# Three residual-plus-norm seams of a transformer kernel: token halves on TensorE, the norm on three engines

**Profile.** One profiled execution on the slowest core, in us unless ns is written; L12 is line 12 of the kernel. 1 busy time (PEld: TensorE's weight loads), 2 busy tenths in 40 slices (PEclk: granted clock), 3 DMA queues, 4 the chain that ended last, 5 costly groups with the idle time before them and its releaser, 6 DMA issues.

```text
span 3539.1 us, 42654 instructions
## 1 busy us (share of the span) xinstructions
PE 3446.3 (97%) x15818; PEld 2815.7 (80%) x15818; DVE 1951.7 (55%) x2300; ACT 1619.9 (46%) x2068; POOL 285.7 (8%) x402
## 2 busy tenths in 40 slices
PE   8999999999999999999999999999989999999998
PEld 7788878888888787777878878888878778888886
DVE  4544475555555755566675545566534745555555
ACT  4544444444444355454444444455545644444443
POOL 0000000000000000002480003000460000000000
PEclk9999999999999999999999999999999999999999
DMA  7555566566556565456556547656544455556553
GB/s 230 167 170 175 178 186 189 180 192 194 183 187 198 156 185 153 128 177 175 184 176 198 188 154 228 198 178 184 167 143 140 152 175 187 188 189 189 189 188 122
DMA packets 335043, 630.09 MB, mean 178 GB/s; under 512 B 33228, under 2 KB 35504, under 8 KB 333376
## 3 DMA queue, kind: packets, MB, share of 16 engines
q1 hardware_dynamic: 330416, 611.59, 55.6%
q0 software_dynamic: 4496, 16.73, 1.6%
HBM read 624.86 MB, written 2.33 MB: 177 GB/s over the span
## 4 chain that ended last, share of the span: by engine, by line
PE 92%; POOL 3%; DVE 3%; ACT 1%; issue 1%; DMA 0%; SPq 0%; ACTq 0%; DVEq 0%
PE psum L257 28%; PE psum L259 27%; PE psum L258 27%; PE psum L311 3%; PE psum L471 1%; PE psum L473 1%; PE psum L472 1%; POOL big L1100 1%; POOL scratch L1102 1%; POOL scratch L1101 1%; DVE weights_lo L219 1%; PE psum L741 0%; ACT weights_hi L212 0%; PE psum L2683 0%; DVE x L1760 0%
## 5 line engine op out<-in xcount | busy, mean ns | idle before, releaser
L219 DVE TENSOR_TENSOR weights_lo<-weights_raw,weights_hi 128x1024 fp32r<-128x1024 f32 x1155 | 1429.1, 1250 | 1219.3 <-ACT weights_hi L212 1218.2
L212 ACT CAST weights_hi<-weights_raw 128x1024 fp32r<-128x1024 f32 x1155 | 1210.1, 1050 | 1710.1 <-PE psum L259 1688.6
L257 PE MATMUL psum<-weights_hi,act_hi 128*128 128x512 f32 x3112 | 1238.6, 398 | 10.2 <-DVE weights_lo L219 5.8
L259 PE MATMUL psum<-weights_hi,act_lo 128*128 128x512 f32 x3112 | 1216.2, 391 | 0.0
L258 PE MATMUL psum<-weights_lo,act_hi 128*128 128x512 f32 x3112 | 1214.4, 390 | 0.0
L257 PEld LDWEIGHTS psum<-weights_hi,act_hi 128*128 128x128 f32 x3112 | 586.0, 188 | 135.6 <-issue 16.4
L259 PEld LDWEIGHTS psum<-weights_hi,act_lo 128*128 128x128 f32 x3112 | 585.2, 188 | 125.5
L258 PEld LDWEIGHTS psum<-weights_lo,act_hi 128*128 128x128 f32 x3112 | 586.5, 188 | 115.5
L257 PE MATMUL psum<-weights_hi,hid_hi 128*128 128x512 f32 x1336 | 530.4, 397 | 3.3 <-DVE weights_lo L219 2.0
L259 PE MATMUL psum<-weights_hi,hid_lo 128*128 128x512 f32 x1336 | 520.8, 390 | 0.0
L258 PE MATMUL psum<-weights_lo,hid_hi 128*128 128x512 f32 x1336 | 520.6, 390 | 0.0
(11 more groups left out here) (389 smaller groups left out, 1750.5 us busy)
## 6 DMA issues: line engine op xcount, KB each, us to landing
weights_raw<-in_ffn_wgu SPq DMA_DIRECT2D x352, 512.0 KB, 4.3
weights_raw<-in_w_ff SPq DMA_DIRECT2D x256, 512.0 KB, 3.9
weights_raw<-in_ffn_wd SPq DMA_DIRECT2D x176, 512.0 KB, 3.8
weights_raw<-in_even_w_in SPq DMA_DIRECT2D x120, 512.0 KB, 3.6
weights_raw<-in_odd_w_in SPq DMA_DIRECT2D x64, 512.0 KB, 3.7
weights_raw<-in_w_in SPq DMA_DIRECT2D x64, 512.0 KB, 3.6
weights_raw<-in_odd_w_o SPq DMA_DIRECT2D x32, 512.0 KB, 3.8
weights_raw<-in_w_out SPq DMA_DIRECT2D x32, 512.0 KB, 3.8
```

The source lines that it names most:

```text
L212: nc.scalar.copy(w_hi[:, u % SPLIT_SLOTS, :size], raw[:, u % RAW_SLOTS, :size]).then_inc(hi_ready, 1)
L219: nc.vector.tensor_tensor(w_lo[:, u % SPLIT_SLOTS, :size], raw[:, u % RAW_SLOTS, :size], w_hi[:, u % SPLIT_SLOTS, :size].bitcast(F32), ALU ...
L257: nc.tensor.matmul(o, ah, wh, start=(k + j == 0), stop=False)
L259: last = nc.tensor.matmul(o, al, wh, start=False, stop=(k + j == kts - 1))
```

**Starting point.**

| what | value |
|---|---|
| median of 3 runs | 3538.91 us (3538.85 to 3539.88) |
| the profiled execution: its own time, its span | 3540.97 us, 3539.1 us |
| mean granted TensorE clock | 0.989 |
| TensorE matmul busy | 3446.3 us (97%) |
| VectorE, ScalarE, GpSimd busy | 1951.7 us (55%), 1619.9 us (46%), 285.7 us (8%) |
| chain that ended last: TensorE, GpSimd, VectorE, ScalarE | 92%, 3%, 3%, 1% |
| split of one unit: ScalarE, VectorE | 1050 ns, 1250 ns |

**Reference program.**

```python
# first block: 2 layers, x is (1, 256, 2048) float32
for l in range(DEPTH):
    h = mixer_even(...) if l % 2 == 0 else mixer_odd(...)      # ends with  o @ w_o
    x = layer_norm(DEEPNORM_ALPHA * x + h, ln1_g[l], ln1_b[l])
    x = layer_norm(DEEPNORM_ALPHA * x + swiglu(x, ffn_wgu[l], ffn_wd[l]), ln2_g[l], ln2_b[l])
# second block: rmsnorm, mixer, rmsnorm, feed-forward (not touched)

def layer_norm(x, g, b, eps=1e-5):
    mu = jnp.mean(xf, -1, keepdims=True)
    var = jnp.mean(jnp.square(xf - mu), -1, keepdims=True)
    return (xf - mu) * lax.rsqrt(var + eps) * g + b
```

**Patch.** At the three seams the last four units of the residual are done for token tile 0 first and then for token tile 1, and the first four units of the lead block likewise. VectorE adds, takes statistics and norms per token tile, and norms only the first column quarter itself, in the old form (subtract the mean and multiply by g; multiply by 1/std and add b). For the other three quarters ScalarE computes x·rstd − mean·rstd in place and GpSimd then multiplies by g and adds b, six pieces of 128 x 512 for each norm. Transposes of the first two quarters are batches of one token tile and four column tiles; the last four batches are as before. The fourth norm keeps its form.

```diff
-    def wait_normed(eng, n):
-
-        eng.wait_ge(ready("x_quarter"), 4 * n)
+    def halves_mm(pe, c, kts, hi, lo, n):
+
+        u0, b0, per = c.n["unit"], c.n["block"], kts // 2
+        for m in range(TT):
+            for i in range(4):
+                b, k, s = b0 + i // per, 2 * (i % per), (u0 + i) % SPLIT_SLOTS
+                if m == 0:
+                    if k == 0:
+                        pe.wait_ge(acc_free[b % 2], c.freed(b - 2))
+                    pe.wait_ge(lo_ready, u0 + i + 1)
+                elif i == 3:
+                    half_turn(pe, c, n, 0, 0)
+                for j in range(2):
+                    wh, wl = (w[:, s, j * BLK:(j + 1) * BLK] for w in (w_hi, w_lo))
+                    ah, al = (a[:, k + j, m * P:(m + 1) * P] for a in (hi, lo))
+                    o = psum[:, 2 * (b % 2) + m, :]
+                    nc.tensor.matmul(o, ah, wh, start=(k + j == 0), stop=False)
+                    nc.tensor.matmul(o, ah, wl, start=False, stop=False)
+                    last = nc.tensor.matmul(o, al, wh, start=False, stop=(k + j == kts - 1))
+                if m == 1:
+                    last.then_inc(w_used, 1)
+                elif k == kts - 2:
+                    last.then_inc(half_done, 1)
+        c.n["unit"] += 4
+        c.n["block"] += 4 // per
+
+    REST = [(0, 1), (0, 2), (0, 3), (1, 1), (1, 2), (1, 3)]
+
+    def normed(eng, n, m, q):
+
+        if q == 0:
+            eng.wait_ge(ready("x_first"), 2 * (n - 1) + m + 1)
+        else:
+            eng.wait_ge(ready("x_rest"), 6 * (n - 1) + REST.index((m, q)) + 1)
+
+    def half_turn(pe, c, n, m, q):
+
+        normed(pe, n, m, q)
+        turn(pe, c, [x[:, m, (4 * q + j) * P:(4 * q + j + 1) * P] for j in range(4)])
+
+    def half_hi(act, c, m, q):
+
+        act.wait_ge(turned, c.now("turn", 1))
+        t = c.n["turn"]
+        nc.scalar.copy(aT_hi[:, 4 * q:4 * q + 4, m * P:(m + 1) * P],
+                       psum[:, 4 + t % 2, :].rearrange("p (k t) -> p k t", k=4)).then_inc(turn_hi, 1)
+        c.n["turn"] += 1
+        c.n["split_turn"] += 1
+
+    def half_lo(dve, c, m, q):
+
+        dve.wait_ge(turn_hi, c.now("split_turn", 1))
+        t = c.n["turn"]
+        nc.vector.tensor_tensor(aT_lo[:, 4 * q:4 * q + 4, m * P:(m + 1) * P],
+                                psum[:, 4 + t % 2, :].rearrange("p (k t) -> p k t", k=4),
+                                aT_hi[:, 4 * q:4 * q + 4, m * P:(m + 1) * P].bitcast(F32),
+                                ALU.subtract).then_inc(turn_free[t % 2], 1)
+        c.n["turn"] += 1
+        c.n["split_turn"] += 1
+
+    def normed_lead_mm(pe, c, n):
+
+        u0, b, t0 = c.n["unit"], c.n["block"], c.n["turn"] - 1
+        turn_a, turn_c, turn_b, turn_d = (t0 + k for k in range(4))
+
+        def products(u, ms):
+            s = (u0 + u) % SPLIT_SLOTS
+            pe.wait_ge(lo_ready, u0 + u + 1)
+            for j in range(2):
+                wh, wl = (w[:, s, j * BLK:(j + 1) * BLK] for w in (w_hi, w_lo))
+                for m in ms:
+                    ah, al = (a[:, 2 * u + j, m * P:(m + 1) * P] for a in (aT_hi, aT_lo))
+                    o = psum[:, 2 * (b % 2) + m, :]
+                    nc.tensor.matmul(o, ah, wh, start=(u + j == 0), stop=False)
+                    nc.tensor.matmul(o, ah, wl, start=False, stop=False)
+                    last = nc.tensor.matmul(o, al, wh, start=False, stop=(2 * u + j == KT_D - 1))
+            if TT - 1 in ms:
+                last.then_inc(w_used, 1)
+
+        def pair_turn(u):
+            normed(pe, n, 1, u // 2)
+            turn(pe, c, [x[:, m, (2 * u + j) * P:(2 * u + j + 1) * P] for j in range(2) for m in range(TT)])
+
+        pe.wait_ge(acc_free[b % 2], c.freed(b - 2))
+        turn_stands(pe, turn_a)
+        products(0, (0,))
+        half_turn(pe, c, n, 0, 1)
+        products(1, (0,))
+        turn_stands(pe, turn_c)
+        products(2, (0,))
+        half_turn(pe, c, n, 1, 0)
+        products(3, (0,))
+        half_turn(pe, c, n, 1, 1)
+        turn_stands(pe, turn_b)
+        products(0, (1,))
+        products(1, (1,))
+        pair_turn(4)
+        turn_stands(pe, turn_d)
+        products(2, (1,))
+        pair_turn(5)
+        products(3, (1,))
+        for u in range(4, LEAD):
+            if u + 2 < LEAD:
+                pair_turn(u + 2)
+            turn_stands(pe, t0 + u)
+            products(u, (0, 1))
+        c.n["unit"] += LEAD
+        c.n["block"] += 1
...
+        def norm_rest(n):
+
+            g, b = ln_vec[n - 1]
+            pool.wait_ge(ready(f"vec{n - 1}"), 32)
+            for i, (m, q) in enumerate(REST):
+                col = slice(q * BLK, (q + 1) * BLK)
+                pool.wait_ge(ready("x_scaled"), 6 * (n - 1) + i + 1)
+                pool_link(pc, nc.gpsimd.tensor_tensor(x[:, m, col], x[:, m, col], g[:, col], ALU.mult))
+                nc.gpsimd.tensor_tensor(x[:, m, col], x[:, m, col], b[:, col], ALU.add).then_inc(ready("x_rest"), 1)
+            for m in range(TT):
+                normed(pool, n, m, 0)
+                normed(pool, n, m, 3)
+
...
-        def layer_norm(n):
-            if upto > n:
-                lead_early(unit_hi, act, c)
-            act.wait_ge(ready("ln_stats"), n)
-            A_(rstd, mean_var[:, :, 1], ACT.Sqrt, bias=eps).then_inc(ready("ln_std"), 1)
-            if upto > n and n < 4:
-                lead_hi(act, c)
+        def normed_lead(n):
+
+            def std(m):
+                act.wait_ge(ready("half_stats"), 2 * (n - 1) + m + 1)
+                A_(rstd[:, m:m + 1], mean_var[:, m, 1:2], ACT.Sqrt, bias=eps).then_inc(ready("half_std"), 1)
+
+            def scaled(m, q):
+                if q == 1:
+                    act.wait_ge(ready("half_scale"), 2 * (n - 1) + m + 1)
+                col = slice(q * BLK, (q + 1) * BLK)
+                A_(x[:, m, col], x[:, m, col], ACT.Identity, scale=rstd[:, m:m + 1],
+                   bias=shift[:, m:m + 1]).then_inc(ready("x_scaled"), 1)
+
+            std(0)
+            unit_hi(act, c, UNIT)
+            scaled(0, 1)
+            unit_hi(act, c, UNIT)
+            half_hi(act, c, 0, 0)
+            unit_hi(act, c, UNIT)
+            scaled(0, 2)
+            half_hi(act, c, 0, 1)
+            unit_hi(act, c, UNIT)
+            scaled(0, 3)
+            std(1)
+            scaled(1, 1)
+            half_hi(act, c, 1, 0)
+            scaled(1, 2)
+            scaled(1, 3)
+            half_hi(act, c, 1, 1)
+            for u in range(4, LEAD):
+                unit_hi(act, c, UNIT)
+                turn_take_hi(act, c, aT_hi[:, 2 * u:2 * u + 2, :].rearrange("p k t -> p (k t)"))
+            c.end = c.n["unit"]
+            c.n["block"] += 1
...
-        def residual(kts, n, scale=ALPHA):
-
-            outs = outs_beside(kts, lambda end, b, j: with_stats(add_out(end, b, x, j, scale), b, j))
+        def residual(kts, n):
+
+            outs_beside(kts, lambda end, b, j: with_stats(add_out(end, b, x, j), b, j))
             for j in range(4):
                 block_split(unit_lo, dve, c, kts, BLK)
-            if upto > n:
-                lead_early(unit_lo, dve, c)
-            for _, out_ in outs:
-                out_()
+            c.stage(None)
+            normed_lead(kts, n)
+
+        def normed_lead(kts, n):
+
+            per = kts // 2
+            nb = 4 // per
+            u0, b0 = c.n["unit"], c.n["block"] - nb
+            g, shift_by = ln_vec[n - 1]
+            first = slice(0, BLK)
+
+            def added(m, i):
+                col = slice((4 - nb + i) * BLK, (5 - nb + i) * BLK)
+                return TENS(x[:, m, col], x[:, m, col], psum[:, 2 * ((b0 + i) % 2) + m, :], ALU.add)
+
+            def second_half(i):
+                dve.wait_ge(w_used, u0 - 4 + per * (i + 1))
+                added(1, i).then_inc(acc_free[(b0 + i) % 2], 1)
+
+            def stats_of(m, i):
+                j = 4 - nb + i
+                return V.bn_stats(stats[:, m, :, :].rearrange("p c s -> p (c s)")[:, 6 * j:6 * j + 6],
+                                  x[:, m, j * BLK:(j + 1) * BLK])
+
+            def aggregate(m):
+                V.bn_aggr(mean_var[:, m, :], stats[:, m, :, :].rearrange("p c s -> p (c s)")).then_inc(ready("half_stats"), 1)
+                dve.wait_ge(ready("half_stats"), 2 * (n - 1) + m + 1)
+
+            def norm_first(m):
+                link(STT(out=x[:, m, first], in0=x[:, m, first], scalar=mean_var[:, m, 0:1], in1=g[:, first],
+                         op0=ALU.subtract, op1=ALU.mult))
+                dve.wait_ge(ready("half_std"), 2 * (n - 1) + m + 1)
+                link(V.reciprocal(rstd[:, m:m + 1], rstd[:, m:m + 1]))
+                TS(shift[:, m:m + 1], mean_var[:, m, 0:1], rstd[:, m:m + 1], -1.0, ALU.mult, ALU.mult).then_inc(ready("half_scale"), 1)
+                STT(out=x[:, m, first], in0=x[:, m, first], scalar=rstd[:, m:m + 1], in1=shift_by[:, first],
+                    op0=ALU.mult, op1=ALU.add).then_inc(ready("x_first"), 1)
+
+            for i in range(nb):
```

(89 more changed lines are left out.)

**Outcome.** About level: a run takes 0.16% less time than it did.

The changed kernel took 3534.61 us (median of 22 runs) beside 3540.42 us for the kernel before in as many: a ratio of 0.9984, 95% interval 0.9978 to 0.9989. That is 5.8 us faster; a gain of 12.6 us had been forecast. One of the 22 runs of the changed kernel was slow (4325.72 us, mean granted clock 0.749) and is not in the ratio. The profiled execution of after spans 3533.0 us, that of before 3539.1 us.

The account below looks back on a forecast made before the run. TensorE was taken to bound the kernel, idle or slowed at three seams. Each seam would lose about 5.3 us in place of 9.5, so three gain 12.6 us: 3526 us, between 3516 and 3539.

Parts of the forecast that it names:

- a seam loses about 9.5 us, 28 us in all, and no more can be won: Three seams: 7.7 us TensorE idle plus 1.8 us slowed transposes and matmuls in each; their 28 us cap the gain.
- VectorE's chain for the first token tile ends 4.8 us after the first half, and the first transposes wait 0.7 us: Seam start: VectorE's steps of about 0.7 us end 4.8 us after the first half, making first transposes 0.7 us late.
- the later waits are 0.5, 0.4, 2.3 and 0.6 us: Later in each seam: TensorE waits for VectorE's splits, transposed batches and second-tile norm; with the first wait 4.5 us.
- no wait is long enough for the clock to fall: In the seams: none of the forecast waits, 4.5 us in all, was expected to lower TensorE's clock.
- GpSimd costs 3.2 us a piece and comes 0.8 us late with the fourth: GpSimd's norm pieces: about 1.5 us per plain operation, 3.2 us a piece; second tile's second quarter 0.8 us late.
- the slow case, 4.5 us a piece: Seams: slow GpSimd makes TensorE wait 5.6, later 1.8 us; clock falls, 13 us lost each, 3549 us; slower: chance 0.13.
- two slow times: GpSimd's 128 x 512 operations in the earlier profile, 1.78 and 2.16 us; with links 4.5 us a piece.

**Why the prediction missed by half.**

The main cause: the work given to GpSimd slows VectorE, which is the engine that TensorE waits for in the seams (a seam is the stretch from the first of the last 48 residual matmuls to the last matmul of the lead block). With GpSimd's operations cut to 8 of 512 columns, so that g and b are left out for the other 504, and nothing else changed, the kernel took 3521.5 us (0.9945 of before) where the full change took 3534.6 (0.9984). With GpSimd multiplying in full and adding b on 8 columns only, it took 3527.2. So GpSimd's load cost about 13 us, more than twice what the change gained, and nearly all of it by way of VectorE: in the seams TensorE waited for GpSimd itself only once, for 0.6 us. The time lies inside the forecast range of 3516 to 3539 us, but the gain, 5.8 us, is less than half of the 12.6 us forecast.

- *That a seam loses about 9.5 us, 28 us in all, and no more can be won*: consistent. In the kernel with hardly any GpSimd work the first seam took 40.9 us, 3.3 us of it waits, with the granted clock at 1.00 throughout. Without waits it would thus take about 37.6 us, so before it lost 9.3 us of 46.9. The changed kernel still loses 9.4 us there, where 5.3 had been forecast. The kernel with hardly any GpSimd work gained 19.4 us in all.
- *That VectorE's chain for the first token tile ends 4.8 us after the first half, and the first transposes wait 0.7 us*: too long. In the first seam the chain took 3.6 us (464.83 to 468.44 us), and that wait did not come. Another did, 0.93 us in the first two seams: a token half goes through a block's matmuls in half the time, so the second block's accumulator is wanted before VectorE has emptied it. In the third seam, where one block is four units long, it is absent.
- *That the later waits are 0.5, 0.4, 2.3 and 0.6 us*: this is the step that failed. In the first seam they were 1.16, 0.96, 2.35 and 1.55 us. The estimate took VectorE's steps at the durations that they have with GpSimd quiet. Beside GpSimd the split of a unit (taking the low part of 128 x 1024 weights) took 1.70 to 2.28 us instead of 1.22, the norm's step 1.31 instead of 0.75. With hardly any GpSimd work the same waits were 0.16, none, 1.73 and 0.48 us, so the order of the work had been judged well enough, if somewhat too high. That 2.35 us came out so near the forecast 2.3 is luck: an estimate that was too high met a stretched chain.
- *That no wait is long enough for the clock to fall*: failed as a consequence. In the first seam the granted clock was 0.56 for 7.7 us behind waits of 2.35 and 1.55 us, the lower of TensorE's two levels (1.2 GHz) for most of that stretch. With GpSimd nearly idle the waits were 1.73 and 0.48 us and the clock stayed at 1.00. Of the 6.1 us between those two versions of the seam (47.0 and 40.9 us), 3.6 us are waits (6.95 and 3.3 us). The remaining 2.5 us are the clock's: they all lie between 480.3 and 488.4 us, where the matmuls start 0.43 us apart instead of 0.23.
- *That GpSimd costs 3.2 us a piece and comes 0.8 us late with the fourth*: the size came out right on average (1.58 and 1.72 us for the two operations), but only because VectorE stretched them; alone they took 1.27 to 1.30 us each. GpSimd entered the sum only as an engine that may deliver late. It did so once, by 0.6 us in the third seam, for the first piece. What it took from VectorE was put at nothing.
- *That the slow case, 4.5 us a piece, makes the kernel slower*: the first four of the six pieces of the first seam did take 3.0 to 4.5 us, because of the same interference, and the first two seams ended no shorter (47.0 us against 46.9). But that case had TensorE waiting for GpSimd, and in those two seams it never did. The third seam gained 3.7 us.

The trace of before held the sign. There, too, a split was stretched beside GpSimd, and the operation whose mean of 1.78 us the forecast took as one of two slow times was 2.28 us long beside splits and 1.30 us without one:

```profile
1758.91 1.84 DVE L219 TENSOR_TENSOR weights_lo<-weights_raw,weights_hi 128x1024 fp32r<-128x1024 f32 x1 [0.39 <-ACT weights_hi L212]
...
1759.63 2.28 POOL L881 TENSOR_TENSOR big<-big,big 128x512 f32<-128x512 f32 x1
...
1773.41 1.30 POOL L881 TENSOR_TENSOR big<-big,big 128x512 f32<-128x512 f32 x1
```

TensorE did not wait between 1752 and 1774 us, so it cost nothing there.

The seams account for 3.5 us of the 6.1 us between the two profiled executions. Most of the rest is one stretch of lower clock in the trace of before, far from any changed line (0.72 over 1450 to 1455 us, behind a wait of 1.83 us). Its absence after can't be credited to the change: the kernel with 8 GpSimd columns, which has the rest of the change, shows 0.71 over 1437.8 to 1442.8 us, behind the same wait.

The Trainium skill, page "SBUF — State Buffer", section "SBUF: two separate sides", says that VectorE and GpSimd share a pair of SBUF ports by an exclusive lock for a whole instruction, that a VectorE operation with two SBUF inputs takes part in it against a GpSimd operation that reads SBUF, and that the loser fully blocks. The traces here agree: a split begun 0.17 us after a 1.29 us GpSimd operation ended 1.09 us behind it, and VectorE's additions of x and PSUM, with one SBUF input, stayed at 0.68 us.

The two parts of the change also divide plainly. With the token halves kept and all the norm left on VectorE, the kernel took 3534.8 us, the same as with ScalarE and GpSimd at work. The transfer took 9 us of work a seam off VectorE (six pieces of 2 x 0.75 us). In the first seam about 3.6 us of that came back as stretched operations and 2.5 us as lower clock, and the seam was no shorter for it (47.0 us against 46.0).

**What to carry to other kernels.**

Before moving work from VectorE to GpSimd, list which VectorE operations will run beside it and read two SBUF tensors: each may be lengthened by nearly a whole GpSimd operation (here from 1.22 us to as much as 2.28, beside operations of 1.3 us). If VectorE's next results are what the bounding engine waits for, the transfer can cost as much as it saves. And judge a change by its parts: here the token halves earned all the gain, and the transfer to ScalarE and GpSimd added none. The transfer without the token halves was not run.

**What the runs showed of the hardware.**

- The blocking goes both ways, and a small operation meets it too. An 8-column GpSimd operation, 0.20 us alone, took 1.17 us when VectorE's split (468.94 to 470.16 us) was under way; it ended 0.07 us behind it:

```profile
468.77 0.20 POOL L1146 TENSOR_TENSOR x<-x,big 128x8 f32<-128x8 f32 x1 [61.96 <-ACT x L1258]
469.06 1.17 POOL L1147 TENSOR_TENSOR x<-x,big 128x8 f32<-128x8 f32 x1
```

- Eight waits of up to 1.6 us, 7.5 us in all, left the granted clock at 1.00 in the first seam with the whole norm on VectorE. Five waits of 6.95 us in all, the longest 2.35, brought it to 0.56 in the changed kernel. Yet one and the same wait of 1.83 us elsewhere was followed by 0.72 and 0.71 in two of the five traces and by 1.00 in the other three, so these runs put no fixed price on a wait of this length.
